# Convolution inputs and taps with the phase as inner partition index, samples' matmuls between the phase matmuls, staging over W5

## What was changed

The partition of an input or a tap row was 32 x phase + channel and becomes 4 x channel + phase. Loads of the inputs X4 and XSV and of the taps then write every fourth partition (a slice like `s:128:4`), and a chunk's taps are loaded by 32 transfers of 32 partitions each, where 14 transfers of 32 to 128 partitions did it. The zero rows of the tap slots are set over all partitions ahead of the load, which waits for that. The samples' matmuls of phases 0 to 3 are issued behind the matmuls of phases 1 to 3, in the same loop. The staging rows CSO lie over W5 in place of slot 2, so that the first window weights of tile 2 are loaded already in the last tile of the GLU stage. The loads of X4 are split: half of the groups go behind the taps of chunk 0. Some `ssm_in` places in the convolution stage move by one or two parts.

```diff
-TAP_MOVES = [(0, 0, 64, 64, 1, 0, 8), (0, 64, 128, 0, 0, 0, 8), (1, 0, 96, 32, 1, 0, 8), (1, 96, 128, 0, 0, 0, 8),
-             (2, 0, 128, 0, 0, 0, 8), (3, 0, 32, 96, 1, 0, 7), (3, 32, 128, 0, 0, 0, 8)]
-TAP_ZEROS = [(0, 0, 64), (8, 64, 128), (9, 0, 96), (17, 96, 128), (26, 0, 32)]
+TAP_ZEROS = [0, 8, 9, 17, 26]
-SSM_IN |= {("C", 5): (3, 0), ("C", 8): (3, 1), ("C", 16): (3, 2), ("C", 20): (3, 3)}
-SSM_IN |= {("C", 29): (4, 0), ("C", 32): (4, 1), ("GB", 1): (4, 2), ("GB", 2): (4, 3)}
+SSM_IN |= {("C", 5): (3, 0), ("C", 10): (3, 1), ("C", 16): (3, 2), ("C", 21): (3, 3)}
+SSM_IN |= {("C", 28): (4, 0), ("C", 32): (4, 1), ("GB", 1): (4, 2), ("GB", 2): (4, 3)}
...
-    CSO = view(WSL, 8192, [(1, 4096)]).bitcast(F32).rearrange("p (g d) -> p g d", g=2)
+    CSO = W5[:].bitcast(F32).rearrange("p (g d) -> p g d", g=2)
...
             elif (t, w) == (2, 0):
-                load("s2", ("win", 2, 0), winsc[0], cv_out.last())
+                load("s2", ("win", 2, 0), winsc[0], P_GLU.at(LAST, 3))
...
-                    SP.dma_start(out=X4[32 * s:32 * s + 32, 4 * c:4 * c + 4, 4:XPITCH],
+                    SP.dma_start(out=X4[s:128:4, 4 * c:4 * c + 4, 4:XPITCH],
...
-            for s, p0, p1, q0, v0, g0, n in TAP_MOVES:
-                v = TAP_ROW[s] + v0
-                SP.dma_start(out=tap_slot(c)[p0:p1, v:v + n, :], in_=full[q0:q0 + p1 - p0, g0:g0 + n, :]).then_inc(*w_in[place].inc())
-                SP.dma_start(out=TWB[p0:p1, c % 2, v:v + n, :], in_=rest[q0:q0 + p1 - p0, g0:g0 + n, :]).then_inc(*w_in[place].inc())
+            for s in range(4):
+                for p in range(4):
+                    carry, q = divmod(p - s - 2, 4)
+                    a0 = 0 if s < 2 else 1
+                    v, n = TAP_ROW[s] - a0 - carry, min(8, 9 + carry)
+                    SP.dma_start(out=tap_slot(c)[p:128:4, v:v + n, :], in_=full[q:128:4, 0:n, :]).then_inc(*w_in[place].inc())
+                    SP.dma_start(out=TWB[p:128:4, c % 2, v:v + n, :], in_=rest[q:128:4, 0:n, :]).then_inc(*w_in[place].inc())
...
+                if (t, k) == (LAST, 5):
+                    win_load(2, 0)
...
-                win_load(2, 0)
-                for g in range(4):
+                AT["cvs"] = cv_out.last()
+                for g in range(2):
                     x4_load(g)
             if i == 16:
-                taps_load(0, P_U.at(0, 16 + 15), AT["cw", 0])
+                taps_load(0, D_SET.at(0, S_T0), AT["cw", 0])
+                for g in range(2, 4):
+                    x4_load(g)
                 for t in (2, 3, 4):
                     us_store(t, 0)
-        taps_load(1, P_U.at(0, 47))
+        taps_load(1, D_SET.at(0, S_T1))
...
-            for s in (ph,) if ph < 4 else range(4):
-                a0 = 0 if s < 2 else 1
-                for a in range(a0, 9):
-                    for jj in range(4):
-                        op = slice(32 * jj, 32 * jj + 32)
-                        lhsT = tap(c, TAP_ROW[s] + a - a0, jj)
-                        if ph < 4:
-                            ins = MM(PS[op, b, :], lhsT=lhsT, rhs=X4[:, 4 * c + jj, a:a + 512], start=(a == a0), stop=(a == 8),
+            a0 = 0 if ph < 2 else 1
+            for a in range(a0, 9):
+                for jj in range(4):
+                    op = slice(32 * jj, 32 * jj + 32)
+                    ins = MM(PS[op, b, :], lhsT=tap(c, TAP_ROW[ph] + a - a0, jj), rhs=X4[:, 4 * c + jj, a:a + 512], start=(a == a0),
+                             stop=(a == 8), skip_group_check=True, tile_position=(0, 32 * jj))
+                    for s in ((), (0, 1), (2,), (3,))[ph]:
+                        smp = MM(PS[op, BANK["cv", 0, 5 * c + 4], 32 * s:32 * s + 32], lhsT=tap(c, TAP_ROW[s] + a - a0, jj),
+                                     rhs=XSV[:, 4 * c + jj, NSEQ * a:NSEQ * a + 2 * NSEQ], start=(a == 0 and s == 0), stop=(a == 8),
                                      skip_group_check=True, tile_position=(0, 32 * jj))
-                        else:
-                            ins = MM(PS[op, b, 32 * s:32 * s + 32], lhsT=lhsT, rhs=XSV[:, 4 * c + jj, NSEQ * a:NSEQ * a + 2 * NSEQ],
-                                     start=(a == 0 and s == 0), stop=(a == 8), skip_group_check=True, tile_position=(0, 32 * jj))
```

More of the change, by code:

```diff
@@ L233 @@
 RUN_STEP |= {("C", l): (2, 1, l) for l in range(1, 5)}
-RUN_STEP |= {("C", 8 + l): (3, 0, l) for l in range(1, 5)}
-RUN_STEP |= {("C", 20 + l): (3, 1, l) for l in range(1, 5)}
+RUN_STEP |= {("C", 10 + l): (3, 0, l) for l in range(1, 5)}
+RUN_STEP |= {("C", 21 + l): (3, 1, l) for l in range(1, 5)}
 RUN_STEP |= {("C", 32 + l): (4, 0, l) for l in range(1, 5)}
@@ L314, in bank_plan @@
     for k in range(40):
-        order.append(("cv", 0, k))
+        if k % 5 < 4:
+            order.append(("cv", 0, k))
+        if k % 5 == 0:
+            order.append(("cv", 0, k + 4))
         ssm_in("C", k)
@@ L524, in build @@
     GL = K.sb("GL", [128, NCH, NTMAX], BF16)
+    IDC = K.sb("IDC", [128, 32], F32)
     K.push_scope()
@@ L904, in samples_move @@
                 for jj in range(4):
-                    SP.dma_start(out=XSV[32 * s:32 * s + 32, jj:32:4, 8 * NSEQ:10 * NSEQ],
+                    SP.dma_start(out=XSV[s:128:4, jj:32:4, 8 * NSEQ:10 * NSEQ],
                                  in_=GLS[32 * jj:32 * jj + 32, :, s, :]).then_inc(*gs_in.inc())
@@ L1010, in sp_program @@
             if k % 5 == 4 and k < 30:
+                if k >= 20:
+                    SP.wait_ge(*D_SET.at(0, (S_T6, S_T7)[k // 5 - 4]))
                 taps_load(k // 5 + 2, P_CV.at(0, k), AT["cw", 1])
@@ L1101, in taps @@
             w4 = VECS[:, V("cw4") + 128 * h:V("cw4") + 128 * h + 128].unsqueeze(2).broadcast_to([128, 128, 32])
-            i4 = ID4[:].unsqueeze(1).broadcast_to([128, 128, 32])
+            i4 = IDC[:].unsqueeze(1).broadcast_to([128, 128, 32])
             if h == 1:
@@ L1348, in conv @@
         def conv(c, ph):
+            if ph == 4:
+                return
             b = bank(("cv", 0, 5 * c + ph))
             if ph == 0:
+                bank(("cv", 0, 5 * c + 4))
                 PE.wait_ge(*AT["x4", c])
@@ L1357, in conv @@
                     PE.wait_ge(*D_SET.at(0, (S_T6, S_T7)[c - 6]))
-            if c == 0 and ph == 4:
+            if c == 0 and ph == 1:
                 PE.wait_ge(*AT["hist"])
                 PE.wait_ge(*AT["gs"])
-            for s in (ph,) if ph < 4 else range(4):
-                a0 = 0 if s < 2 else 1
-                for a in range(a0, 9):
-                    for jj in range(4):
-                        op = slice(32 * jj, 32 * jj + 32)
-                        lhsT = tap(c, TAP_ROW[s] + a - a0, jj)
-                        if ph < 4:
-                            ins = MM(PS[op, b, :], lhsT=lhsT, rhs=X4[:, 4 * c + jj, a:a + 512], start=(a == a0), stop=(a == 8),
+            a0 = 0 if ph < 2 else 1
[7 more added lines that the diff above has]
+                                     rhs=XSV[:, 4 * c + jj, NSEQ * a:NSEQ * a + 2 * NSEQ], start=(a == 0 and s == 0), stop=(a == 8),
                                      skip_group_check=True, tile_position=(0, 32 * jj))
-                        else:
-                            ins = MM(PS[op, b, 32 * s:32 * s + 32], lhsT=lhsT, rhs=XSV[:, 4 * c + jj, NSEQ * a:NSEQ * a + 2 * NSEQ],
-                                     start=(a == 0 and s == 0), stop=(a == 8), skip_group_check=True, tile_position=(0, 32 * jj))
             ins.then_inc(*P_CV.inc(0, 5 * c + ph))
+            if ph == 3:
+                smp.then_inc(*P_CV.inc(0, 5 * c + 4))
         def conv_stats(n):
@@ L1711, in act_program @@
                 ACT.wait_ge(*AT["gs"])
+                ACT.wait_ge(*AT["cvs"])
             b = BANK["cv", 0, k]
@@ L2034, in tap_zeros @@
         def tap_zeros(c):
-            for v, p0, p1 in TAP_ZEROS:
-                ins = DVE.memset(tap_slot(c)[p0:p1, v, :], 0.0)
+            if c < 2:
+                DVE.wait_ge(*P_U.at(0, (31, 47)[c]))
+            for v in TAP_ZEROS:
+                ins = DVE.memset(tap_slot(c)[:, v, :], 0.0)
                 if c < 2:
-                    ins = DVE.memset(TWB[p0:p1, c, v, :], 0.0)
+                    ins = DVE.memset(TWB[:, c, v, :], 0.0)
             ins.then_inc(*D_SET.inc(0, {0: S_T0, 1: S_T1, 6: S_T6, 7: S_T7}[c]))
@@ L2198, in dve_program @@
         dv(DVE.tensor_scalar(out=IDB[:], in0=IDX, scalar1=0.0, scalar2=None, op0=ALU.is_equal))
+        DVE.tensor_reduce(out=IDC[:], in_=IDF[:].rearrange("p (c s) -> p c s", s=4), axis=mybir.AxisListType.X, op=ALU.add)
         for s in range(4):
@@ L2235, in dve_program @@
             DVE.wait_ge(*AT["gl", LAST, c])
+        DVE.wait_ge(*AT["cvs"])
         DVE.memset(CVN[:, :, 0:NMETA], 0.0)
@@ L2425, in _pack_vecs @@
             w[0:31] = np.asarray(inp["conv_w"], f32).reshape(31, D)
-            w = w.reshape(8, 4, 8, 4, 32).transpose(1, 4, 2, 0, 3)
-            a = np.concatenate([w[..., 0:3].reshape(4, 32, 8, 24), w[..., 3]], axis=3).reshape(128, 256)
```

(4 more changed lines are left out.)

## The program it belongs to

```python
glu = cg[..., :CONV_WIDTH] * jax.nn.sigmoid(cg[..., CONV_WIDTH:])
hist = jnp.concatenate([conv_buf.astype(glu.dtype), glu], axis=1)
new_buf = hist[:, -(CONV_K - 1):]
cv = causal_depthwise_conv(hist, p['conv_w'], p['conv_b'])   # width 31
cv = jax.nn.silu(layer_norm(cv, p['conv_ln_g'], p['conv_ln_b']))
```

## Where the time went without the edit

| | us |
|---|---|
| median of 3 runs | 1559.53 (1558.12 to 1660.01) |
| profiled execution, its own time | 1558.39 |
| its span (slowest core, core 3) | 1557.4 |
| spans of the 8 cores | 1525.7 to 1557.4 |
| TensorE matmuls busy (share) | 1280.5 (82%) |
| VectorE busy | 887.3 (57%) |
| ScalarE busy | 501.3 (32%) |
| GpSimd busy | 434.3 (28%) |

### One profiled run, no edit

How to read it: one execution, slowest core, us unless ns; L and a number is a source line. 1 busy time by engine, 2 the same in 40 slices (tenths; PEclk the granted TensorE clock), 3 DMA queues, 4 the chain that set the end, 5 groups by cost and what they waited for, 6 DMA issues and landing times.

```text
span 1557.4 us, 31411 instructions; the slowest of 8 cores (1525.7 to 1557.4 us)
## 1 busy us (share of the span) xinstructions
PE 1280.5 (82%) x11700; PEld 700.6 (45%) x11700; DVE 887.3 (57%) x1679; ACT 501.3 (32%) x871; POOL 434.3 (28%) x621
## 2 busy tenths in 40 slices
PE   3567778748376578899879999889999999999994
PEld 2336545435143344455555554445445545544442
DVE  6764567616513588777601589877432243234786
ACT  3345333213254367614744300222203303302331
POOL 4458165653856670000000000000000162001343
PEclk9879898879787899999989999999999999999997
DMA  9767524668858321126596336001302302203112
GB/s 272 127 112 149 173 59 89 85 154 190 185 114 157 86 52 27 28 62 186 190 245 147 64 135 154 1 28 37 73 1 54 55 1 55 54 0 68 69 68 81
DMA packets 89169, 151.25 MB, mean 97 GB/s; under 512 B 43951, under 2 KB 67439, under 8 KB 81053
## 3 DMA queue, kind: packets, MB, share of 16 engines
q1 hardware_dynamic: 77565, 101.01, 25.7%
q0 software_dynamic: 8720, 34.61, 12.7%
q10 hardware_dynamic: 2736, 13.63, 2.7%
HBM read 147.63 MB, written 37.38 MB: 119 GB/s over the span
## 4 chain that ended last, share of the span: by engine, by line
PE 56%; DVE 17%; issue 9%; DMA 6%; SPq 6%; ACT 5%; POOL 1%; DVEq 1%; ACTq 0%; POOLq 0%
PE PS L1286 19%; PE PS L1304 16%; PE PS L1295 7%; PE PS L1495 4%; PE PS L1318 3%; PE PS L1368 2%; DMA HJ<-hbsc 2%; DMA TWB<-cwsc 1%; SPq L919 1%; SPq L920 1%; DVE R L2333 1%; DMA WA<-winsc 1%; ACT L1552 1%; PE PS L1343 1%; ACT CVN L1552 1%
## 5 line engine op out<-in xcount | busy, mean ns | idle before, releaser
L1304 PE MATMUL PS<-WSL,H 128*128 128x512 bf16 x1088 | 236.1, 379 | 9.1 <-DVE H L2291 9.1
L1089 POOL DMA_DIRECT2D WSL<-wall x25 | 13.8, 551 | 706.6 <-PE PS L1304 250.6
L1552 ACT ACTIVATE H<-PS,VECS 128x432 bf16<-128x432 f32 (+1 forms) x160 | 98.2, 622 | 303.8 <-PE PS L1286 303.8
L1295 PE MATMUL PS<-XB,WSL 128*128 128x440 bf16 (+1 forms) x800 | 168.7, 367 | 32.7 <-ACT G L1552 11.3
L1304 PEld LDWEIGHTS PS<-WSL,H 128*128 128x128 bf16 x1088 | 106.1, 98 | 138.1 <-issue 11.1
L2367 DVE TENSOR_TENSOR R<-PS,R 128x512 f32<-128x512 f32 x136 | 93.9, 691 | 117.2 <-PE PS L1304 116.9
L2291 DVE TENSOR_TENSOR H<-H 128x432 bf16<-128x432 bf16 (+1 forms) x160 | 72.6, 465 | 124.8 <-ACT H L1552 124.0
L1295 PEld LDWEIGHTS PS<-XB,WSL 128*128 128x128 bf16 x800 | 78.7, 100 | 112.3 <-issue 49.5
L1286 PE MATMUL PS<-X,WSL 128*128 128x432 bf16 (+1 forms) x640 | 123.0, 354 | 5.6 <-DVE X L2347 5.6
L1286 PE MATMUL PS<-X,WS 128*128 128x432 bf16 (+1 forms) x640 | 119.6, 347 | 0.0
L1295 PE MATMUL PS<-XB,W 128*128 128x440 bf16 (+1 forms) x480 | 101.2, 364 | 7.0 <-DVE GL L2031 7.0
(11 more groups left out here) (237 smaller groups left out, 2181.3 us busy)
## 6 DMA issues: line engine op xcount, KB each, us to landing
WSL<-wall POOLq DMA_DIRECT2D x25, 1024.0 KB, 9.1
WSL<-winsc ACTq DMA_DIRECT2D x11, 1024.0 KB, 9.5
XS<-xp SPq DMA_DIRECT2D x15, 512.0 KB, 9.1
R<-xp SPq DMA_DIRECT2D x15, 512.0 KB, 5.5
yp<-R SPq DMA_DIRECT2D x15, 512.0 KB, 2.7
WA<-winsc SPq DMA_DIRECT2D x5, 1024.0 KB, 8.8
WS<-wall POOLq DMA_DIRECT2D x5, 1024.0 KB, 7.9
hbsc<-HB SPq DMA_DIRECT2D x10, 440.0 KB, 8.5
```

What stands on the lines that cost most here:

```text
L1295: ins = MM(shifts(b, t), lhsT=wm[:, kc, o4 * 128:(o4 + 1) * 128], rhs=x[:, kc], start=(kc == 0), stop=(kc == 7))
L1304: ins = MM(PS[:, b, :], lhsT=cols(act, 128 * r, 128)[:, kc, :], rhs=wm[:, kc, :], start=(kc == 0 and bias is None), stop=(kc == 7))
L1552: return ACT.activation(out=out, in_=in_, func=func, bias=bias, scale=scale)
```

## Forecast, written ahead of the run

It took the convolution stage to be bound by tap loads, not TensorE: 1559.5 - 18 - 5 + 18 + 8 - 4 = 1558.5 us, said as 1562 for hb stores caught in the longer queue; range 1530 to 1615.

## Measured

Change in run time: +3.6%.

| | before | after |
|---|---|---|
| median of 4 runs each, us | 1560.93 | 1620.3 (1608.5 to 1627.32) |
| ratio, with its 95% interval | | 1.0361 [1.0216, 1.0507] |
| profiled execution, its own time / span, us | 1558.39 / 1557.4 | 1627.32 / 1626.3 |
| spans of the 8 cores, us | 1525.7 to 1557.4 | 1583.7 to 1626.3 |

The change made the kernel 3.6% slower. In what follows a median can include executions in which the cores of one die ran longer at a lower granted clock; the ratio to the kernel before, measured on the same chip, leaves them out.

The account below looks back on a forecast made before the run.

Parts of the forecast that it names:

- The bound before: Convolution stage, 380 to 517 us: bound by tap loads, not TensorE; one chain of issue, landing and matmuls carries two chunks.
- four links of it: Tap loads, convolution stage: 4.5 us more for the load of chunk 1 and in each of three later chains, 18 us.
- a floor of 102 us: Convolution stage: seven tap loads keep SyncE busy 102 us at least, so it can't get much shorter than 137 us.
- the price of an issue: Tap loads on SyncE: at the shortest 0.42 us and some gap, 32 issues take about 14.5 us, 4.5 us more.
- The input loads moved behind the first taps: Convolution stage: input loads behind the taps of chunk 0 delay those of chunk 1 by some 8 us more.
- The 18 us won ahead of the stage: First window weights of tile 2 no longer wait for stores out of their slot; TensorE's 18.1 us wait goes, 18 us.
- The 5 us counted: Samples' matmuls, convolution stage: spreading them among phases should remove a 10.8 us issue gap, mostly beside a load; 5 us gained.
- The strongest way to the slower side: Convolution matmuls: small ones hold back the next column group, chunk 23 us, kernel about 1610 us; slower by over 2%: 0.31.
- Landing: Tap loads, convolution stage: landing may fall by 1 us in each of four loads, giving back 4 us.

## Afterwards

### Why the prediction was wrong

The prediction was 1562 us, no real change; the kernel took 1620.3 us and was 3.6% slower. The main cause: the convolution stage became bound by the time that the SyncE queue needs to issue transfers. A chunk's taps take 32 issues in place of 14 and each is dearer, so that the load of a chunk went from 9.5 to 22.3 us (core 0, mean of seven), and the stage from 123.0 to 202.6 us (medians of 8 cores). With the old layout of the partitions and its 14 transfers put back alone, the stage fell to 144.1 us and the kernel to 1561.8 us.

- **The bound before: right for before, wrong for after.** The prediction took a chain of load, landing and matmuls, one for each two chunks, and charged the longer load to four links of it. That chain has slack in the queue: before, SyncE stood 16 to 23 us in the stage until a slot came free. With loads of 22 us, two of them (44 us) are longer than one link of the chain (22 us of issue, 2.7 us of landing and about 10 of matmuls), the queue never stands, and all seven loads behind the beginning of the stage pay. On core 0 they took 155.9 us where they took 66.8, 89 us more; the queue's other work in the stage grew by 15 us, the waits for a slot (20.5 us) went, and the end behind the last issue was 3 us shorter: 80 us, as measured. The prediction named 7 loads as a floor of 102 us and compared that floor with the stage of 137 us, but left out the queue's other work (34 us on core 0) and did not price both bounds side by side.
- **The step that failed most: the price of an issue.** It took the shortest, 0.42 us and some gap, 14.5 us for 32. Measured was 0.59 us at a cadence of 0.64 us, 20.5 us, and 22.0 with longer ones. 0.42 us is indeed what an issue of 32 adjacent partitions takes: with 32 transfers of that kind the stage was 175.4 us and the kernel 1579.5 us. Writing every fourth partition, in taps and input loads, adds 0.17 us to an issue, and the stage is 27 us longer. The row was read right, but for a form of transfer that the change gives up.
- **The input loads moved behind the first taps: too small.** They were put at 8 us. On core 0 the 24 issues run from 350.6 to 368.5 us, 17.9 us, of which 14.6 lie in the stage; as the queue is the bound, these are paid in full.
- **The 18 us won ahead of the stage: right in size by luck, wrong in worth.** The stage began 18.4 us earlier (358.9 instead of 377.3 us), but not by the window weights alone, to which the 18 us were put. With only the staging rows moved over W5 and those weights loaded earlier, on the kernel before, it began 11.5 us earlier; in the changed kernel with the old layout, having all input loads ahead of the first taps began it 13 us later than having half of them behind. And where SyncE sets the pace, an earlier beginning becomes a longer wait. The staging alone gave a ratio of 0.9924 [0.9849, 0.9999], some 12 us.
- **The samples' matmuls: the gap went, the time did not.** Issue gaps ahead of them fell from 13.2 to 4.7 us, yet with them put back into a part of their own the stage took 201.6 us against 202.6 and the kernel 1607.3 us against 1620.3, with intervals that overlap. The 5 us counted were hidden behind the loads. The prediction put no cost to the bank that the samples now hold for a whole chunk. With the old layout and its 14 transfers back, the stage was still 21 us longer than before the change, although TensorE waited no longer for taps (20.4 us against 24.4); it waited 13.3 us for ScalarE at a bank, where it had not waited before. That points to the interleaving, but no run takes it out in that kernel.
- **The strongest way to the slower side: near in time by chance, wrong in mechanism.** It said that a small matmul behind a big one on the same column group would hold up the other groups, a step of 0.85 us and a kernel of 1610 us. A step took 0.24 us where it took 0.21. The Trainium skill (TensorE: Matmul & The Clock Gate, Part 3, The mechanism) says that matmuls keep strict program order in start and end; held to that, a step of this order would have taken the 0.85 us, and the trace does not agree.
- **Landing.** It fell from between 4.4 and 7.1 us (medians by core and line) to 2.7 us, where 1 us was credited. It bought next to nothing, as the queue ahead of it was the bound, and for the taps it was no merit of the layout: 32 transfers into adjacent partitions landed in 2.9 us. The Trainium skill (SBUF — State Buffer, Door 1: The DMA port swizzle) says that the partitions of a transfer decide how many of the 16 ports it reaches. For the taps the spread moved landing by 0.2 us; the input loads, 32 transfers either way, landed in 3.7 us spread and 6.1 us adjacent (medians, core 2; 3.4 and 3.6 us on core 4), which fits on all cores but one, though spread they were also issued at a slower pace (0.60 us each against 0.43).
- **Queue or transfers.** With half of the tap transfers of chunks 2 to 7 issued from ScalarE the stage fell from 202.6 to 163.6 us. The Trainium skill (DMA: Bandwidth & Descriptors, Issuing engines are not separate DMA queues) has it that a second issuing engine saves issue time alone, "which is usually small relative to the DMA itself". The first half agrees. The second holds for one transfer, whose issue of 0.59 us is small beside its landing of 2.7 us, but not for the stage: the issues of a queue follow one another every 0.64 us while the landings overlap, and so the issues are what the stage is made of.

Open: how much the split of the input loads costs, and what makes the stage longer with the old layout. With the input loads all ahead of the first taps again (old layout, 14 transfers) the kernel went from a ratio of 1.0097 [1.004, 1.0154] to 0.9986 [0.9934, 1.0038], at the edge of what the intervals tell apart, and its stage still took 141.8 us against 123.0 before the change.

### What to carry to other kernels

Count the issues of a transfer queue as work of an engine: number times the cadence, for all that the queue has to do in the stretch, and put that sum beside the chain of load and use; the longer of the two is the bound, and a wait of the queue for a free slot is the slack that a change may use up. When a layout splits a load into more and differently shaped transfers, price one by a transfer of the same shape, not by the shortest on the page. Time won ahead of a stage counts only if the engine or queue that bounds the stage can begin earlier too. Where the matmuls of two results are interleaved, the bank of each is held to the end: look who waits for the next bank.

### What the runs showed of the hardware that was not expected

- In these runs a partition step of 4 in the destination made an issue on SyncE dearer. For the taps, where the source is stepped too, 0.59 us against 0.42 (32 partitions each). The input loads show it with an unchanged source: 0.58 us at the shortest and 0.60 in the median after, 0.38 and 0.44 before (core 2).
- A chunk's taps went out as 32 transfers where there were 14, over the same bytes. That shortened the time to landing of each to 2.7 to 2.9 us, against 4.5 us in the median with 14 (core 2, old layout put back). Why was not tested.
- Small matmuls between big ones on the same column group cost 0.03 us a step (0.24 against 0.21) where one follows each big one, and 0.05 us (0.26) where two do.
- On cores 2 and 3 of the profiled execution after, the part behind the convolution took 1068.4 and 1062.6 us where the other six took 1033.7 to 1042.0. On core 2 the 1088 feed-forward matmuls of L1315 took 395 ns on average where they took 379 before, with a mean granted clock of 0.883 (0.886 on core 3) against 0.905 to 0.921 on the six other cores. No run here shows what brought the clock down; it adds to the profile's 1626 us, but the other six cores, at 1583.7 to 1613.5 us, are slower than all of the kernel before without it.
